# Earlier loads of the raw up weights, and a reordered VectorE program in the last group, in the feed-forward stage of a one-core decoder step

## The diff under test

The queue that loads the raw up weights of chunk c + 1 no longer waits for the low halves of chunk c's sums (`uw_lo` at 2c); it waits for the low halves of chunk c's raw blocks (2c - 1) and for GpSimd's sums of chunk c (`f_sums`). In the last group VectorE's program is reordered: each tile's addition of the down product now stands before the norm of the tile ahead of it; the last tile is handled on its own, in halves, as before; and the addition of the sample rows' parts stands before the second tile's norm.

```diff
@@ -1813,7 +1813,8 @@
                         sp.dma_start(SDOWN, w_down[0, c * P:(c + 1) * P]).then_inc(d_in, 16)
                         if c + 1 < NCH:
                             if c:
-                                sp.wait_ge(uw_lo, 2 * c)
+                                sp.wait_ge(uw_lo, 2 * c - 1)
+                                sp.wait_ge(f_sums, c)
                             cols = slice((c + 1) * P, (c + 2) * P)
                             sp.dma_start(F[:, A11:A12 + 1].rearrange("p s k n -> p (s k) n"), w_up_v[:, :, 0, cols]).then_inc(f_in, 16)
                             sp.dma_start(F[:, A21], w_up_v[:, 0:4, 1, cols]).then_inc(f_in, 16)
@@ -2246,30 +2247,20 @@
                         nc.vector.scalar_tensor_tensor(HRES[:, NT], DB[0].rearrange("p b n -> p (b n)"), UNDOWN, HRES[:, NT], ALU.mult,
                                                        ALU.add).then_inc(acc_done, 1)
 
-                    def final(j, t, n):
+                    def final_add(t):
+                        src = {3: 1, 4: 2, 5: 0, 6: 2, 7: 0}.get(t, t)
+                        if t == NT:
+                            dve.wait_ge(s_summed, 1)
+                            for half in range(2):
+                                mm = nc.vector.tensor_copy(HRES[:NB, t, half * 512:(half + 1) * 512], PS[:NB, 2 + 3 * half])
+                            mm.then_inc(added, 1)
+                            return
+                        dve.wait_ge(downed, FIRST + t + 1)
+                        nc.vector.scalar_tensor_tensor(HRES[:, t], DB[src].rearrange("p b n -> p (b n)"), UNDOWN, HRES[:, t],
+                                                       ALU.mult, ALU.add).then_inc(added, 1)
+
+                    def spread(j, n):
                         u = j % 2
-                        src = {3: 1, 4: 2, 5: 0, 6: 2, 7: 0}.get(t, t)
-                        if t == NT - 1:
-                            for c in range(2):
-                                cols = slice(c * 512, (c + 1) * 512)
-                                dve.wait_ge(downed, FIRST + t + 1 + c)
-                                nc.vector.scalar_tensor_tensor(HRES[:, t, cols], DB[src][:, c], UNDOWN, HRES[:, t, cols],
-                                                               ALU.mult, ALU.add).then_inc(added, 1)
-                                dve.wait_ge(added, FIRST + j + 1 + c)
-                                nc.vector.bn_stats(BST[:, u, c], HRES[:, t, cols]).then_inc(stats, 1)
-                        else:
-                            if t == NT:
-                                dve.wait_ge(s_summed, 1)
-                                for half in range(2):
-                                    mm = nc.vector.tensor_copy(HRES[:n, t, half * 512:(half + 1) * 512], PS[:n, 2 + 3 * half])
-                                mm.then_inc(added, 1)
-                            else:
-                                dve.wait_ge(downed, FIRST + t + 1)
-                                nc.vector.scalar_tensor_tensor(HRES[:, t], DB[src].rearrange("p b n -> p (b n)"), UNDOWN, HRES[:, t],
-                                                               ALU.mult, ALU.add).then_inc(added, 1)
-                            dve.wait_ge(added, FIRST + j + 1)
-                            for c in range(2):
-                                nc.vector.bn_stats(BST[:n, u, c], HRES[:n, t, c * 512:(c + 1) * 512]).then_inc(stats, 1)
                         dve.wait_ge(stats, 2 * j + 2)
                         nc.vector.bn_aggr(MV[:n, u], BST[:n, u].rearrange("p a b -> p (a b)")).then_inc(aggr, 1)
                         dve.wait_ge(aggr, j + 1)
@@ -2278,15 +2269,42 @@
                         nc.vector.tensor_scalar(VE[:n, u:u + 1], MV[:n, u, 1:2], EPS, None, ALU.add).then_inc(var_ready, 1)
                         if j == 0:
                             dve.wait_ge(ln_in, 32)
-                        for c in range(2 if t == NT - 1 else 1):
-                            cols = slice(c * 512, (c + 1) * 512) if t == NT - 1 else slice(0, D)
-                            nc.vector.scalar_tensor_tensor(HRES[:n, t, cols], HRES[:n, t, cols], MV[:n, u, 0:1], LNP[:n, 0, cols],
+
+                    def final_norm(j, t, n):
+                        u = j % 2
+                        dve.wait_ge(added, FIRST + j + 1)
+                        for c in range(2):
+                            nc.vector.bn_stats(BST[:n, u, c], HRES[:n, t, c * 512:(c + 1) * 512]).then_inc(stats, 1)
+                        spread(j, n)
+                        nc.vector.scalar_tensor_tensor(HRES[:n, t], HRES[:n, t], MV[:n, u, 0:1], LNP[:n, 0],
+                                                       ALU.subtract, ALU.mult).then_inc(gained, 1)
+
+                    def last_tile(j, t):
+                        u = j % 2
+                        halves = [slice(c * 512, (c + 1) * 512) for c in range(2)]
+                        for c, cols in enumerate(halves):
+                            dve.wait_ge(downed, FIRST + t + 1 + c)
+                            nc.vector.scalar_tensor_tensor(HRES[:, t, cols], DB[0][:, c], UNDOWN, HRES[:, t, cols],
+                                                           ALU.mult, ALU.add).then_inc(added, 1)
+                            dve.wait_ge(added, FIRST + j + 1 + c)
+                            nc.vector.bn_stats(BST[:, u, c], HRES[:, t, cols]).then_inc(stats, 1)
+                        spread(j, P)
+                        for cols in halves:
+                            nc.vector.scalar_tensor_tensor(HRES[:, t, cols], HRES[:, t, cols], MV[:, u, 0:1], LNP[:, 0, cols],
                                                            ALU.subtract, ALU.mult).then_inc(gained, 1)
-                        if t == NT - 1:
-                            for c in range(2):
-                                cols = slice(c * 512, (c + 1) * 512)
-                                dve.wait_ge(xn_ready, j + 1 + c)
-                                nc.vector.tensor_tensor(Y[:, u, cols], Y[:, u, cols], LNP[:, 1, cols], ALU.add).then_inc(y_end, 1)
+                        for c, cols in enumerate(halves):
+                            dve.wait_ge(xn_ready, j + 1 + c)
+                            nc.vector.tensor_tensor(Y[:, u, cols], Y[:, u, cols], LNP[:, 1, cols], ALU.add).then_inc(y_end, 1)
+
+                    def final_tiles(g):
+                        final_add(LAST[0])
+                        for j, t in enumerate(LAST[:-1]):
+                            if j + 1 < NT:
+                                final_add(LAST[j + 1])
+                            if j == 1:
+                                add_parts(g)
+                            final_norm(j, t, NB if t == NT else P)
+                        last_tile(NT, NT - 1)
 
                     for g, chunks in enumerate(GROUPS):
                         for c in chunks:
@@ -2301,10 +2319,7 @@
                                 add(g, t)
                             add_parts(g)
                         else:
-                            for j, t in enumerate(LAST):
-                                if t == 3:
-                                    add_parts(g)
-                                final(j, t, NB if t == NT else P)
+                            final_tiles(g)
```

## The program it belongs to

```python
def conv_ffn(h, prefix, w_up, conv_w, conv_b, w_down):
    T = h.shape[1]
    u = h @ w_up
    up = jnp.concatenate([prefix.astype(u.dtype), u], axis=1)
    c = conv_b + sum(conv_w[j] * up[:, j:j + T] for j in range(CONV_W))
    a, g = jnp.split(c, 2, axis=-1)
    return (a * jax.nn.gelu(g)) @ w_down, up[:, T:]

def channel_and_embed(h, mix, p, prefix, ...):
    h1 = layer_norm(ALPHA * h + mix, ln1_g, ln1_b)
    f, conv_state = conv_ffn(h1, prefix, w_up, conv_w, conv_b, w_down)
    e = jax.nn.sigmoid(h1 @ w_ple_gate) * (p @ w_ple_proj)
    return layer_norm(ALPHA * h1 + f + e, ln2_g, ln2_b), conv_state
```

## Baseline

| | before |
|---|---|
| median of 3 runs (lowest to highest) | 1482.68 us (1481.89 to 1488.26) |
| profiled execution: its time / its span | 1480.41 us / 1478.6 us |
| PE, busy | 1358.1 us (92%) |
| DVE, busy | 957.9 us (65%) |
| ACT, busy | 539.3 us (36%) |
| POOL, busy | 425.6 us (29%) |
| mean granted TensorE clock | 0.976 of full speed |

### Profiler output for the unedited kernel

One profiled execution on the slowest core, in us unless ns is written; L12 is line 12 of the kernel. 1 busy time (PEld: TensorE's weight loads), 2 busy tenths in 40 slices (PEclk: granted clock), 3 DMA queues, 4 the chain that ended last, 5 costly groups with the idle time before them and its releaser, 6 DMA issues. The chain is left out here.

```text
span 1478.6 us, 21899 instructions
## 1 busy us (share of the span) xinstructions
PE 1358.1 (92%) x8208; PEld 674.7 (46%) x8208; DVE 957.9 (65%) x1793; ACT 539.3 (36%) x862; POOL 425.6 (29%) x425
## 2 busy tenths in 40 slices
PE   2699999979899889899998899999999999999986
PEld 1455555545555444345443344444444444444432
DVE  8566766738567647586745687158871588616766
ACT  3312212227566631043223554035530365304522
POOL 6301110134344302323423333013340144201336
PEclk9999999989999988999999899999999999999998
DMA  7111111027677759550003221012310122101202
GB/s 236 43 29 44 35 38 34 11 80 129 125 158 154 145 108 268 171 179 11 8 1 105 72 77 52 1 45 84 86 43 0 58 72 86 43 0 58 72 15 107
DMA packets 183735, 114.05 MB, mean 77 GB/s; under 512 B 83551, under 2 KB 168495, under 8 KB 183367
## 3 DMA queue, kind: packets, MB, share of 16 engines
q1 hardware_dynamic: 183631, 112.65, 28.5%
HBM read 83.77 MB, written 10.15 MB: 64 GB/s over the span
## 5 line engine op out<-in xcount | busy, mean ns | idle before, releaser
L1848 PE MATMUL PS<-all_MT,all_WS 128*128 128x512 f16 x1056 | 241.7, 382 | 12.0 <-ACT ffn_UC L2067 11.6
L1906 PE MATMUL PS<-ffn_WD,ffn_HG 128*128 128x512 f16 x1032 | 225.0, 380 | 1.8 <-DVE all_HRES L2268 1.8
L1848 PE MATMUL PS<-all_HT,all_WS 128*128 128x512 f16 x792 | 181.9, 379 | 6.0 <-PEq L1415 2.8
L477 PE MATMUL PS<-all_WS,all_HT 128*128 128x512 f16 x768 | 172.5, 382 | 4.8 <-SPq L431 4.8
L1848 PEld LDWEIGHTS PS<-all_MT,all_WS 128*128 128x128 f16 x1056 | 103.0, 100 | 136.2 <-ACT ffn_UC L2067 16.5
L1906 PEld LDWEIGHTS PS<-ffn_WD,ffn_HG 128*128 128x128 f16 x1032 | 101.1, 98 | 125.6 <-issue 2.9
L838 PE MATMUL PS<-all_WS,all_HT 128*128 128x384 f16 x768 | 131.6, 329 | 2.8 <-SPq L731 2.8
L2169 DVE SCALAR_TENSOR_TENSOR ffn_C<-ffn_UC,all_CWS,ffn_C 128x511 f32<-128x511 f32 (+1 forms) x132 | 109.4, 829 | 29.7 <-ACT ffn_C L2036 25.3
L1848 PEld LDWEIGHTS PS<-all_HT,all_WS 128*128 128x128 f16 x792 | 75.4, 98 | 99.1 <-ACT ffn_UC L2071 7.1
L2125 POOL TENSOR_TENSOR ffn_HG<-ffn_C,ffn_HG 128x1032 f16<-128x1032 f32 x22 | 62.2, 2829 | 201.7 <-ACT ffn_HG L2010 201.7
L477 PEld LDWEIGHTS PS<-all_WS,all_HT 128*128 128x128 f16 x768 | 75.5, 99 | 90.3 <-SPq L431 5.2
(11 more groups left out here) (268 smaller groups left out, 2223.3 us busy)
## 6 DMA issues: line engine op xcount, KB each, us to landing
all_WS<-in_w_down SPq DMA_DIRECT2D x22, 512.0 KB, 3.3
ffn_F<-in_w_up SPq DMA_DIRECT2D x21, 512.0 KB, 4.0
ffn_F<-in_w_up SPq DMA_DIRECT2D x42, 256.0 KB, 4.6
all_STG<-in_w_in SPq DMA_DIRECT2D x32, 256.0 KB, 3.3
all_STG<-in_w_in SPq DMA_DIRECT2D x32, 192.0 KB, 3.0
samples_KC<-in_cache_k_win SPq DMA_DIRECT2D x24, 256.0 KB, 4.2
all_HRES<-in_x_prompt SPq DMA_DIRECT2D x8, 512.0 KB, 7.8
out<-attention_QKV SPq DMA_DIRECT2D x64, 64.0 KB, 1.6
```

The costliest lines, as they stand in the source:

```text
L477: mm = nc.tensor.matmul(Z(p, s)[:n], HT[:, a, k, s * P:s * P + n], WS[:, slot, b, k, :], start=(k == 0 and (a, b) == (0, 0)), stop=(k == K ...
L1848: mm = nc.tensor.matmul(out, UW[:, u, a, s, k], rhs(b, k), start=(start and k == ks[0] and (a, b) == (0, 0)), stop=(stop and k == ks[-1] a ...
L1906: mm = nc.tensor.matmul(db[:, half], HG[:, a, l, t * P:(t + 1) * P], WD[:, b, l, half * 512:(half + 1) * 512], start=(l == 0 and (a, b) == ...
```

## Expected

TensorE was taken to bound the feed-forward stage, waiting mostly for ScalarE's second snapshot, but not the last group. Gains of 5.5 + 1.2 + 2.8 + 1.5 = 11 us gave 1471.7 us, range 1465.0 to 1478.5.

## Measured

Change in run time: -1.2%.

The changed kernel took 1467.93 us (median of 4 runs, 1464.87 to 1469.59), measured beside the kernel before at 1484.2 us: a ratio of 0.9882 with a 95% interval of 0.986 to 0.9903, some 16.3 us less. The forecast was 1471.7 us in a range of 1465.0 to 1478.5.

The account below looks back on a forecast made before the run.

Parts of the forecast that it names:

- four gains: Feed-forward stage: 5.5 us of wait and 1.2 of slow products in chunk two, 2.8 in later chunks, 1.5 in the end.
- The bound: Feed-forward stage: TensorE bounds it, idle 11.6 us before products of sums, mostly for ScalarE's second snapshot, delayed by GpSimd's late sums.
- The second chunk: Raw load issued 4.3 us earlier; TensorE's 8.26 us wait shrinks by 5.5 us, and its slow products give back 1.2.
- The slow products behind the wait: Second chunk: TensorE's next 12 products took 5.19 us where the mean makes 2.75; about half of 2.4 us returns.
- The later chunks: Loads go about 3 us earlier, ending most of the remaining 3.3 us of TensorE waits; counted as 2.8 us.
- The last group: Additions run ahead, so TensorE's waits of 1.84 and 2.80 us go; the chain to the last store gains 1.5 us.
- TensorE is not the bound there: Last group: VectorE and GpSimd's two operations a tile bound it, up to the shift before the last store; gain 1.5 us.
- The way to the other side: Earlier GpSimd sums meet VectorE's convolution taps, stretching both 0.9 us in 20 steps, 18 us against 11; about 1490 us; slower 0.04.

## Afterwards

### Why the prediction was right, and where its sizes were off

The main cause of the measured 16.3 us, for more than half of them, is one load. The raw up weights that are loaded during the second of the 22 chunks came too late, because their load waited for the low halves of the sums of the chunk before. With the early issue given to that load alone the kernel took 1476.38 us beside 1487.45, a ratio of 0.9935 (0.9911 to 0.9959), and the stretch up to the second chunk fell from 43.73 to 34.86 us. The earlier loads in all chunks, without the reordered last group, gave 0.9889 (0.9866 to 0.9913), nearly the whole change at 0.9882 (0.986 to 0.9903). The forecast named this cause, and added up four gains to 11 us. All four were too small, so no error made up for another; by the trace they come to 16.6 us.

1. **The bound.** The prediction said that TensorE bounds the stage, that its waits for ScalarE's second snapshot are what can be had, 11.6 us, and that the late sums of the weights cause them. The waits went (11.6 us to 0.8), and the stage fell from 698.59 to 681.97 us. The runs refine the cause. With ScalarE taking that snapshot ahead of the sums' high halves and the loads left late, the 8.26 us wait vanished in the second chunk but 4.58 us came back at the next snapshot. Over that chunk and the next ScalarE's order was worth 4.3 us, against 8.8 for the earlier loads. That kernel as a whole was slower, 1.0041 (1.0018 to 1.0064), but its edit also delays VectorE and all later loads, so it says nothing clean of the later chunks.

2. **The second chunk: 6.7 us were forecast, 9.0 came.** Both terms were too small. The wait was to shrink by 5.5 us; it fell from 8.26 to 0.78, less a wait of 1.15 at the first snapshot where 0.22 had been, which makes 6.55. The sums ended 7.1 us earlier in the chunk: 4.2 by the earlier issue, less 0.3 by a longer landing, and 3.2 since the four sums took 5.1 us in place of 8.3. The prediction named that stretching but counted only 1.2 us for it. The slow products behind the wait were to give back half of 2.4 us, and gave back all: 12 products took 5.19 us at a granted clock of 0.52, close to the lower of TensorE's two levels (1.2 of 2.4 GHz), after the wait of 8.26 us, and 2.76 us at 1.00 after a wait of 0.78. The Trainium skill, in "TensorE: Matmul & The Clock Gate", Part 1, ties that clock to how busy TensorE has lately been; the trace agrees.

3. **The later chunks: 2.8 us were forecast, 4.9 came.** The sum took only the waits that the profile lists, 3.3 us, and TensorE lost more than those: from one chunk's sample products to the next, within a group, the later chunks took 19.35 to 20.61 us before and 19.35 to 19.51 after, and no execution shows less than 19.35. The stretch from the second to the last chunk went from 583.42 to 578.55 us. The loads were to go 3 us earlier. In the chunk that was read closely the load was issued 4.8 us earlier (4.09 us ahead of the sample products in place of 0.71 behind them), and GpSimd's sums start 6.3 us earlier (1.57 us after the sample products in place of 7.83), the most of any chunk; in half of the later ones it was over 4 us. Of the 4.8 us the old wait alone was 3.4; the rest came because VectorE, for which the load still waits, was itself earlier. The load also landed 1.5 us faster. ScalarE's gelu, the last operation ahead of the second snapshot, waited for VectorE's taps 33.3 us in 19 times before and 12.7 in 5 after, so VectorE has a part in this. How the 4.9 us divide between the sums and VectorE's taps is open.

4. **The last group: 1.5 us were forecast, 2.8 came.** With the reorder alone its last stretch took 68.72 us, as after the whole change; the times of that run, 0.9987 (0.9967 to 1.0007), can't tell it from nothing. The step that was mis-sized is "TensorE is not the bound there". It holds for the new order alone: counted from the group's first product, TensorE's last one ends 6.4 us sooner, and only 2.8 us of that reach the end. With the old order the program ended 13.0 us after TensorE's last product in all four executions, and in two of them the clock fell to 0.72 behind a wait of 2.80 us, which cost 1.6 us; without that the reorder saves 1.1 us.

5. **The way to the other side** was that GpSimd's sums, moved forward, meet the convolution's taps on VectorE and stretch them by 0.9 us a step. They did: the second tap of the first half, 830 ns on average, took 1400, the taps of that half together took 31.8 us more over the stage, and GpSimd's four sums of a later chunk took 5.7 us on average in place of 5.3. But the samples' taps, which the sums had met before, went from 634 to 243 ns, 88 times, 34.6 us less. The collision was moved, not added, and to a place where TensorE hardly waits for it: its waits at the snapshots after the second chunk were 3.4 us before, and none over 0.15 us is left. The Trainium skill's "GPSIMD Engine Reference", section 1, states that GpSimd shares its SBUF interfaces with VectorE, with contention for VectorE instructions of two SBUF inputs. The trace agrees: two taps of two SBUF inputs took 3.38 us beside the sums against 1.53 without, while an addition with one input in PSUM took 0.68 us both beside them and without.

### What to carry to other kernels

Ask of every load which of its waits protects data, and which only happens to come last: here the raw blocks were free 2.4 to 7.9 us before the wait ended, 3.4 in most chunks, and the 4.3 us of one chunk of 22 decided 9 us. Late data is paid for at whichever operation of an in-order engine stands behind it, so reordering that engine moves part of the wait to the next one, here 4.58 of 8.26 us; bring the data earlier. And when a shared resource is contended, ask not whether a shift makes a new collision but which one it replaces, and which of the two lies on the path.

### What the runs showed of the hardware

- A small operation loses about as much as a large one: four VectorE operations of 8 elements a partition took 3.85 us beside GpSimd's additions and 0.76 us without them, 0.8 us more each, and two of 511 and 510 elements took 3.38 us against 1.53, 0.9 us more each.
- A wait of the same length does not always cost clock: behind 2.80 us of idle TensorE the granted clock of the next 6 us was 0.72 in two executions and 1.00 in two others, 1.6 us apart in the end.
- The feed-forward stage's first product came at 780.01 to 787.48 us in the six profiled executions, though the stages ahead of it are the same in all. Marks inside the stage were needed to see effects of 1 to 5 us.
